# Summing softplus blocks ahead of the matmul, and one masked copy per level

### Which function is being tuned?

```python
def stick_breaking_block(q, k, v, q_pos, k_pos):
    z = jnp.einsum('bqhd,bkhd->bhqk', q, k).astype(jnp.float32) * (HEAD_DIM ** -0.5)
    earlier = k_pos[None, :] < q_pos[:, None]
    log_one_minus = jnp.where(earlier, jax.nn.log_sigmoid(-z), 0.0)
    between = lax.cumsum(log_one_minus, axis=3, reverse=True) - log_one_minus
    w = jnp.where(earlier, jnp.exp(jnp.where(earlier, jax.nn.log_sigmoid(z) + between, 0.0)), 0.0)
    return jnp.einsum('bhqk,bkhd->bqhd', w.astype(v.dtype), v)
...
def hgrn2_chunk(S, inp):
    q, k, v, g = inp
...
    diag = jnp.einsum('bhaik,bhajk,bhaijk->bhaij', qs, ks, decay) * tri
    scores = off + jnp.einsum('bhaij,ac->bhaicj', diag, jnp.eye(n, dtype=diag.dtype))
    o = o + jnp.einsum('bhts,bhsv->bhtv', scores.reshape(bn, h, c, c), v)
```

### Which lines change?

VectorE now adds up, for each head, the softplus of later key blocks that one matmul can take together: `later` has three tiles of 128 columns, block 1 + block 2 for query 2, block 1 + (block 2 + block 3) for query 3, and block 2 + block 3 for query 3. ScalarE and VectorE split them into later_hi and later_lo. TensorE multiplies minus ones with the nearest later block alone (three matmuls of 128 columns) and with these sums (one of 256, one of 128). It waits for later_lo before. `later` and later_hi lie in the space of qk_sq, later_lo behind the rest of the work area; so SyncE's first load of x_old in layer 0 waits for stage_c of the last head and no longer for its normalised keys (qk_normed). In layer 1 the four masked copies of a level become one, with the mask repeated over the four blocks.

```diff
+        later = work[:, 0:3 * P]
+        later_hi = work_r("later_hi", 3 * P, 3 * P)
+        later_lo = work_r("later_lo", c.at + 2 * Z_ALL + 6 * P, 3 * P)
...
-                                sp_eng.wait_ge(qk_normed if l == 0 else r_own, H)
+                                sp_eng.wait_ge(stage_c if l == 0 else r_own, H)
...
-                for part_ in (sp_hi, sp_lo):
-                    for b in range(NB):
-                        for later in range(b + 1, NB):
-                            pe.matmul(M[b][:, (later - b) * P:Z_LEN[b]], neg_ones[:],
-                                      part_[:, Z_COL[later]:Z_COL[later] + Z_LEN[later]], start=False, stop=True,
-                                      skip_group_check=True)
+                pe.wait_ge(later_lo_ready, h + 1)
+                for part_, sums in ((sp_hi, later_hi), (sp_lo, later_lo)):
+                    for out, rhs in ((M[0][:, P:2 * P], part_[:, Z_COL[1]:Z_COL[1] + P]),
+                                     (M[1][:, P:2 * P], part_[:, Z_COL[2]:Z_COL[2] + P]),
+                                     (M[2][:, P:2 * P], part_[:, Z_COL[3]:Z_COL[3] + P]),
+                                     (M[0][:, 2 * P:4 * P], sums[:, 0:2 * P]),
+                                     (M[1][:, 2 * P:3 * P], sums[:, 2 * P:3 * P])):
+                        pe.matmul(out, neg_ones[:], rhs, start=False, stop=True, skip_group_check=True)
...
                     func(sp_hi, za, ACT.Copy).then_inc(sp_hi_ready, 1)
+                    act.wait_ge(later_ready, h + 1)
+                    func(later_hi, later, ACT.Copy).then_inc(later_hi_ready, 1)
...
+                    ch.wait()
+                    dve.wait_ge(soft, h + 1)
+                    dve.wait_ge(qkn_lo_ready, h + 1)
+                    ch.done(dve.tensor_tensor(later[:, 2 * P:3 * P], column(2, 3), column(3, 3), ALU.add))
+                    ch.done(dve.tensor_tensor(later[:, 0:P], column(1, 2), column(2, 2), ALU.add))
+                    ch.wait()
+                    dve.tensor_tensor(later[:, P:2 * P], column(1, 3), later[:, 2 * P:3 * P], ALU.add
+                                      ).then_inc(later_ready, 1)
                 elif u == 4:
...
                     dve.tensor_tensor(sp_lo, za, sp_hi.bitcast(F32), ALU.subtract).then_inc(sp_lo_ready, 1)
+                    dve.wait_ge(later_hi_ready, h + 1)
+                    dve.wait_ge(later_ready, h + 1)
+                    dve.tensor_tensor(later_lo, later, later_hi.bitcast(F32), ALU.subtract).then_inc(later_lo_ready, 1)
...
-                for b in range(NB):
-                    dst = A[:, b * P:(b + 1) * P].rearrange("p (b j) -> p b j", j=2 * m)[:, :, m:2 * m]
-                    src = M[bank][:, b * 64:(b + 1) * 64].rearrange("p (b j) -> p b j", j=m)
-                    ins = dve.copy_predicated(dst, msk, src)
-                    if b < NB - 1 or m <= SAMPLE // 2:
-                        ch.done(ins)
+                dst = A[:, 0:SEQ].rearrange("p (n b j) -> p n b j", n=NB, j=2 * m)[:, :, :, m:2 * m]
+                src = M[bank][:, 0:NB * 64].rearrange("p (n b j) -> p n b j", n=NB, j=m)
+                ins = dve.copy_predicated(dst, msk.unsqueeze(1).broadcast_to([P, NB, 64 // m, m]), src)
```

More of the change, by code:

```diff
@@ L191, in encoder_step @@
                       for i, n in enumerate(("v_hi", "v_lo"))]
-        assert c.at + 2 * Z_ALL + 6 * P <= WORK
+        later = work[:, 0:3 * P]
+        later_hi = work_r("later_hi", 3 * P, 3 * P)
+        later_lo = work_r("later_lo", c.at + 2 * Z_ALL + 6 * P, 3 * P)
+        assert 6 * P <= 2 * T
+        assert c.at + 2 * Z_ALL + 9 * P <= WORK
         c = Carve()
@@ L264, in encoder_step @@
         soft = sem("softplus"); sp_hi_ready = sem("sp_hi_ready"); sp_lo_ready = sem("sp_lo_ready")
+        later_ready = sem("later_sums"); later_hi_ready = sem("later_hi_ready"); later_lo_ready = sem("later_lo_ready")
         stage_c = sem("att_cumulated"); k_last_copied = sem("k_last_copied")
@@ L1198, in att_dve, with column @@
                         ins.then_inc(soft, 1) if k == 2 else ch.done(ins)
+                    def column(block, query):
+                        at = Z_COL[block] + (query - block) * P
+                        return za[:, at:at + P]
+                    ch.wait()
[6 more added lines that the diff above has]
+                                      ).then_inc(later_ready, 1)
                 elif u == 4:
@@ L1281, in put @@
                 msk = level_mask[:, MASK_COL[m]:MASK_COL[m] + 64].bitcast(I32).rearrange("p (b j) -> p b j", j=m)
-                for b in range(NB):
-                    dst = A[:, b * P:(b + 1) * P].rearrange("p (b j) -> p b j", j=2 * m)[:, :, m:2 * m]
-                    src = M[bank][:, b * 64:(b + 1) * 64].rearrange("p (b j) -> p b j", j=m)
-                    ins = dve.copy_predicated(dst, msk, src)
-                    if b < NB - 1 or m <= SAMPLE // 2:
-                        ch.done(ins)
+                dst = A[:, 0:SEQ].rearrange("p (n b j) -> p n b j", n=NB, j=2 * m)[:, :, :, m:2 * m]
+                src = M[bank][:, 0:NB * 64].rearrange("p (n b j) -> p n b j", n=NB, j=m)
+                ins = dve.copy_predicated(dst, msk.unsqueeze(1).broadcast_to([P, NB, 64 // m, m]), src)
                 if m <= SAMPLE // 2:
+                    ch.done(ins)
                     dst = A[:, SEQ:T].rearrange("p (b j) -> p b j", j=2 * m)[:, :, m:2 * m]
@@ L1476, in _ @@
                 with dve.Fori(0, H - 1) as h:
-                    ch.enter(h, 5 if l == 0 else 53)
+                    ch.enter(h, 7 if l == 0 else 35)
                     for u in range(HEAD_HALVES):
```

### Where does the old version spend its time?

How to read it: one execution, slowest core, us unless ns; L and a number is a source line. 1 busy time by engine, 2 the same in 40 slices (tenths; PEclk the granted TensorE clock), 3 DMA queues, 4 the chain that set the end, 5 groups by cost and what they waited for, 6 DMA issues and landing times. The chain is left out here.

```text
span 2372.7 us, 46285 instructions
## 1 busy us (share of the span) xinstructions
PE 2333.4 (98%) x18457; PEld 2310.9 (97%) x18457; DVE 1252.3 (53%) x2278; ACT 1021.1 (43%) x1386; POOL 96.2 (4%) x95
## 2 busy tenths in 40 slices
PE   7999999999999999999999999999999999998999
PEld 6999999999999999899999999999999999997999
DVE  6444444444444444432357777777777777776221
ACT  5444444444444444532344444444444444444221
POOL 6000000000000000310100000000000000003000
PEclk9999999999999999999999999999999999998999
DMA  7333222222222222254532222222222222212542
GB/s 236 100 87 87 85 85 85 85 85 85 85 85 85 85 85 83 62 156 116 143 91 75 74 73 69 71 73 74 69 71 73 74 74 74 74 48 57 149 118 78
DMA packets 388088, 211.29 MB, mean 89 GB/s; under 512 B 9091, under 2 KB 378294, under 8 KB 388022
## 3 DMA queue, kind: packets, MB, share of 16 engines
q1 hardware_dynamic: 340182, 181.19, 26.8%
q10 hardware_dynamic: 47872, 29.64, 4.1%
HBM read 186.41 MB, written 24.38 MB: 89 GB/s over the span
## 5 line engine op out<-in xcount | busy, mean ns | idle before, releaser
L474 PE MATMUL psum<-act_hi,w_hi 128*128 128x272 f32 x5120 | 1081.5, 293 | 13.5 <-DVE act_lo L1152 5.3
L474 PE MATMUL psum<-act_hi,w_lo 128*128 128x272 f32 x5120 | 1063.1, 289 | 0.0
L474 PE MATMUL psum<-act_lo,w_hi 128*128 128x272 f32 x5120 | 1060.0, 289 | 0.0
L1143 DVE TENSOR_TENSOR w_lo<-w_raw,w_hi 128x1024 fp32r<-128x1024 f32 x320 | 400.5, 1252 | 859.3 <-ACT w_hi L785 859.2
L474 PEld LDWEIGHTS psum<-act_hi,w_hi 128*128 128x128 f32 x5120 | 805.7, 189 | 16.6 <-DVE act_lo L1152 4.4
L474 PEld LDWEIGHTS psum<-act_lo,w_hi 128*128 128x128 f32 x5120 | 807.9, 189 | 0.0
L474 PEld LDWEIGHTS psum<-act_hi,w_lo 128*128 128x128 f32 x5120 | 803.4, 190 | 0.0
L785 ACT ACTIVATE w_hi<-w_raw 128x1024 fp32r<-128x1024 f32 x320 | 338.0, 1057 | 680.8 <-PE psum L474 634.7
L785 ACT ACTIVATE work<-work 128x544 f32<-128x544 f32 (+2 forms) x368 | 261.4, 723 | 313.0 <-DVE work L1266 198.7
L785 ACT ACTIVATE work<-psum 128x512 f32<-128x512 f32 (+5 forms) x256 | 111.3, 483 | 148.8 <-PE psum L465 115.1
L450 POOL TENSOR_TENSOR act_lo<-full,act_hi 128x544 fp32r<-128x544 f32 x24 | 37.1, 1548 | 1905.5 <-DVE act_lo L1152 1876.5
(11 more groups left out here) (205 smaller groups left out, 1710.3 us busy)
## 6 DMA issues: line engine op xcount, KB each, us to landing
w_raw<-in_w_in SPq DMA_DIRECT2D x256, 512.0 KB, 4.0
w_raw<-in_w_out SPq DMA_DIRECT2D x64, 512.0 KB, 6.3
out<-work ACTq DMA_DIRECT2D x48, 256.0 KB, 2.4
x_residual<-work ACTq DMA_DIRECT2D x32, 272.0 KB, 3.8
work<-x_residual SPq DMA_DIRECT2D x32, 272.0 KB, 3.0
full<-in_x_prompt SPq DMA_DIRECT2D x3, 1024.0 KB, 11.5
work<-in_cache_k ACTq DMA_DIRECT2D x16, 128.0 KB, 2.3
work<-in_cache_v ACTq DMA_DIRECT2D x16, 128.0 KB, 4.1
```

The costliest lines, as they stand in the source:

```text
L474: mm = pe.matmul(acc[par][:, j, :], w[:, slot, k % KH, :], a[:, k, j * HT:(j + 1) * HT], start=(k == 0 and n == 0), stop=(k == KT - 1 and ...
L1143: dve.tensor_tensor(w_lo[:, slot], w_raw[:, slot], w_hi[:, slot].bitcast(F32), ALU.subtract).then_inc(lo_ready, 1)
```

### What were the times without the change?

| what | value |
|---|---|
| median of 3 runs | 2374.85 us (2374.75 to 2374.86) |
| the profiled execution | 2374.45 us, its span 2372.7 us |
| TensorE busy, of the span | 2333.4 us, 98%, 18457 matmuls |
| VectorE, ScalarE, GpSimd busy | 1252.3 us, 1021.1 us, 96.2 us |
| mean granted clock of TensorE | 0.996 |
| loop over heads, layer 0 and layer 1 | about 110 to 970 us, about 1260 to 2130 us |

### What was expected?

TensorE was taken as the bound, busy every microsecond mid-loop and waiting only at the layers' ends. Terms -5.55 + 7.0 + 2.5 - 0.45 = +3.5 us gave a median of 2378.3 us; the forecast's own range was 2376 to 2380.5.

### Did it help?

Run time stayed within half a per cent, up by 0.15%.

The changed kernel takes **2377.95 us** in the median (2376.30 to 2379.85 over 20 runs), the kernel before 2374.78 beside it: a ratio of 1.0015, with a 95% interval from 1.0008 to 1.0022. A second set of runs of the same kernel gave 2378.71 and 1.0014 (1.0005 to 1.0023). So the change costs some 3 us. The forecast was 2378.3.

The account below looks back on a forecast made before the run.

Parts of the forecast that it names:

- Loop, -5.55: Minus-ones matmuls on TensorE: 0.37 us less a head, over fifteen heads in the attention loop, -5.55 us.
- The prices by width: Minus-ones matmuls: 0.177 us each for 384 columns, 0.117 for 256, 0.11 for 128.
- 128-column matmuls under 0.10 apart: Sign in the profile after that the prediction was wrong: 128-column matmuls closer than 0.10 us.
- Sums and subtraction in the loop, nothing: Added VectorE sums and subtraction and ScalarE copy in the attention loop stay hidden from TensorE; cost nothing.
- the bound of 0 to +0.5: Sums in the sixteenth attention head fit in VectorE's wait for sp_hi: zero, up to +0.5 us.
- SyncE's wait, +7.0: Attention layer's end: later residual loads delay weights, ScalarE's split and exponentials, so last-head mixing starts later; +7.0 us.
- The low clock, +2.5: After TensorE's 7.4 us idle, the attention layer's last mixing stage runs at half speed; +2.5 us, bounds 0 and +5.
- The third rival, 0.20: Clock falls in the 1.64 us wait before the last cumulated stage; 3.1 us later, 2381.4 us, chance 0.20.
- Masked copies, -0.45: Second layer: one copy saves 0.19 us a level; only the last head gains, -0.45 us, bounds 0 and -0.6.

Follow-up runs that it names:

- the version with 8 matmuls: The changed kernel plus 8 filler float32 matmuls on TensorE in the wait before the last head's cumulated stage in the attention layer; 2377.77 us.
- the wait alone: The kernel before with only SyncE's wait ahead of the attention layer's first residual loads moved to the last head's cumulated stage; 2384.29 us.
- busy before mixing, 28: The changed kernel plus 28 filler float32 matmuls on TensorE in the wait before the attention layer's last mixing stage; 2377.22 us.
- split behind: The changed kernel, with half tile g0+4 split after the exponentials on ScalarE and after sp_lo on VectorE in the last attention head; 2374.45 us.
- the copies alone: The kernel before with only the one masked copy per level in place of four; 2373.46 us.
- sums elsewhere, busy, 8: The changed kernel with sums in other memory, SyncE's old wait, and 8 filler matmuls before the last cumulated stage; 2366.91 us.

### Why was the prediction right, and where by luck?

The chain it named is the one that happened: SyncE held back by the aliased memory, the split ahead of the exponentials on ScalarE, and TensorE idle before mixing. Its terms, against the traces:

- **Loop, -5.55.** 0.364 us a head, -5.5; the two starts of the last head differ by 5.54, though the spread of the launches is in that. The size is right. The pace of the weight loads, 0.11 us apart, fits it: 14 matmuls with minus ones in 1.495 us are 0.107 each, 16 in 1.859 were 0.116. The prices by width hold for the sum alone. A 256-column matmul and the 128-column one behind it take 0.23 us together, as 0.117 + 0.11 has it, but the single records give 0.17 and 0.06, and 128-column matmuls under 0.10 apart were named as a sign of being wrong.
- **Sums and subtraction in the loop, nothing.** Right; no wait appears. In the last head the bound of 0 to +0.5 held: +0.29. At full clock another 0.2 us shows, the wait for later_lo in the version with 8 matmuls. But the consequence was not in the sum: the clock fell behind the 1.93 us wait.
- **SyncE's wait, +7.0.** From the cumulated stage's end to mixing, 4.83 us became 12.62, +7.8, against 7.4 in the prediction (its 7.0 included the 0.37 that the stage was to save). The landing was 5.70 us (995.50 to 1001.20), near the 5.2. TensorE's idle part of it was 6.80 us, under the 7.4 foreseen, since its fill work behind the cumulated stage ran at the low clock until 996.5; in the kernel with the wait alone, where it did not, the idle time was 7.88.
- **The low clock, +2.5.** Mis-sized. In mixing it cost 1.55 us (4.03 less 2.48), not a full second stage length, because it rises again before the stage ends: the last matmuls of that stage, from 1010.35 on, are spaced as at full clock. The 28 matmuls show the cause: with TensorE busy through the wait, the clock is 1.00 and the stage takes 2.50.
- **The third rival, 0.20, happened as well.** Its mechanism was the clock falling before the cumulated stage. It was priced at 3.1 us and left out of the sum. The stage took 5.00 us, 2.1 over the 2.92 that the sum implies and 1.8 over the 3.23 with the gap filled; 2.3 us come back by the ruler when it is filled.
- **Masked copies, -0.45.** Too small. Their own saving was right, 0.19 a level (and six levels, not seven: the last has no masked copy), but the recurrence layer's end gave 2.25. Of that, 1.33 comes by own_lo's chain: 0.2 from the second copy and 1.13 from the multiplication that no longer meets GpSimd; the first copy's saving is lost, since the next two multiplications stand beside GpSimd's work in both kernels, and the second of them starts 9.10 and 9.09 us into the stretch. The other 0.9 is a shorter low stretch behind own_lo. The copies do not secure that part, as the end of this section shows.

The missed terms are the last three, and the errors nearly cancel. At the attention layer's end it is +11.34 instead of +9.5: 2.1 more for the cumulated stage, 0.4 for the wait and 0.3 for the sums, 0.95 less for mixing. At the other end it is -2.25 instead of -0.45. The time came out within half a microsecond; without that luck it would have been off by 2.

What stays open: why the last head of the recurrence layer takes 31.3 us in six of the traces with merged copies (the two of after among them) and 32.3 to 32.6 in three. The traces say where: own_lo ends TensorE's wait 17.66 to 17.69 us into the stretch in all nine, so the difference lies behind it, in the clock. Windows of 7 us from just behind there, of after, of busy before mixing, 28, and of split behind:

```profile
2160.10:2167.10 7.00, 7.00 (x45) 6.89 (x46) 5.66 (x15) 2.41 (x4) 2.37 (x3) 0.76 0.69 202
2158.50:2165.50 7.00, 7.00 (x36) 6.81 (x36) 5.70 (x15) 2.41 (x4) 2.38 (x2) 0.60 0.62 187
2152.30:2159.30 7.00, 7.00 (x33) 6.81 (x34) 5.69 (x15) 2.41 (x4) 2.38 (x2) 0.55 0.61 185
```

The waits ahead were 3.60, 4.89 and 3.82 us, so the length of the wait alone does not decide how long the clock stays low, and no run isolates what does.

### What carries over to other kernels?

When a change puts new data into shared memory, follow the semaphore that guards that memory to every queue that waits on it, and down those queues: here the sums save 5.5 us, and the DMA wait that their address moved costs 9.9 by itself; another address keeps the saving and leaves the wait where it was. A stage at the end of a layer can pay for a wait twice, once in the wait and once in TensorE's clock behind it, so price the next stage at half speed as the upper bound and check what hangs on its end. And when launches differ by more than the effect, measure from a common instruction of the program.

### What was not expected of the hardware?

At one and the same place, the wait before the last cumulated stage, the clock held after 1.64 to 1.66 us (three traces: before, the wait alone, the copies alone) and was low after 1.91 to 1.94 us (six traces: after twice, and four versions of it). Filling the wait with matmuls held the clock in both kernels in which it was tried. That the extra quarter of a microsecond made the difference is not shown, for waits of one length went both ways elsewhere. At the start of the recurrence layer's last head TensorE waits 2.05 to 2.07 us in all eleven traces; behind it the clock fell in nine, and held in two (busy before mixing, 28, and sums elsewhere, busy, 8). Three microseconds behind that wait, of after and then of busy before mixing, 28:

```profile
2142.40:2145.40 3.00, 2.89 (x18) 2.78 (x19) 3.00 (x7) 3.00 (x8) 0.00 (x0) 0.67 0.00 0
2140.80:2143.80 3.00, 2.58 (x21) 2.33 (x21) 3.00 (x7) 3.00 (x7) 0.00 (x0) 1.00 0.00 0
```

The 2.5 us wait at 54 us, too, was followed by the lower level in nine traces and by the full clock in two. So a new wait of this size is a risk to price, and not a loss to count on.
